# A hybrid decoder step: two projections take centred, unscaled tiles, and the norm's scale is multiplied in after them

**Trace summary.** One profiled execution on the slowest core, in us unless ns is written; L12 is line 12 of the kernel. 1 busy time (PEld: TensorE's weight loads), 2 busy tenths in 40 slices (PEclk: granted clock), 3 DMA queues, 4 the chain that ended last, 5 costly groups with the idle time before them and its releaser, 6 DMA issues.

```text
span 1676.8 us, 23634 instructions
## 1 busy us (share of the span) xinstructions
PE 1581.2 (94%) x8965; PEld 1371.5 (82%) x8965; DVE 1272.8 (76%) x1237; ACT 1052.6 (63%) x961; POOL 98.6 (6%) x155
## 2 busy tenths in 40 slices
PE   8899988899997999999999999999999999999991
PEld 7789977899996998887887887887887887887881
DVE  5786554467444656888888888889889889889887
ACT  4984243556334333777777777777777777777772
POOL 3105000011000011000000000000000000002001
PEclk9999998899998997999999999999999999999996
DMA  9747603498553543999999999999999999999991
GB/s 272 217 128 268 218 14 101 151 307 296 180 185 120 181 154 120 391 367 349 387 365 350 385 367 349 386 364 352 383 365 353 381 362 359 380 362 361 395 364 64
DMA packets 228401, 480.26 MB, mean 286 GB/s; under 512 B 9756, under 2 KB 69164, under 8 KB 228041
## 3 DMA queue, kind: packets, MB, share of 16 engines
q1 hardware_dynamic: 217000, 439.33, 73.6%
q0 software_dynamic: 11344, 40.12, 7.0%
HBM read 452.88 MB, written 26.77 MB: 286 GB/s over the span
## 4 chain that ended last, share of the span: by engine, by line
PE 88%; ACT 6%; DVE 4%; issue 1%; DMA 1%; DVEq 0%; SPq 0%; ACTq 0%; POOLq 0%
PE bank L1864 13%; PE bank L1865 13%; PE bank L1868 13%; PE bank L1893 11%; PE bank L355 6%; PE bank L364 6%; PE bank L356 6%; PE bank L1899 6%; ACT high L336 2%; PE bank L1623 1%; PE bank L1754 1%; PE bank L1760 1%; PE bank L1755 1%; PE bank L1644 1%; PE bank L1876 1%; DVE low L341 1%
## 5 line engine op out<-in xcount | busy, mean ns | idle before, releaser
L341 DVE TENSOR_TENSOR low<-raw,high 128x2048 fp32r<-128x2048 f32 x408 | 931.2, 2290 | 250.0 <-ACT high L336 249.8
L336 ACT ACTIVATE high<-raw 128x2048 fp32r<-128x2048 f32 x408 | 779.8, 1917 | 286.4 <-PE bank L1868 105.1
L1864 PE MATMUL bank<-high,xgh 128*128 128x512 f32 x896 | 359.7, 401 | 0.0
L1865 PE MATMUL bank<-high,xgl 128*128 128x512 f32 x896 | 355.5, 397 | 0.0
L355 PE MATMUL bank<-xh,high 128*128 128x264 f32 x864 | 231.6, 299 | 16.8 <-ACT xh L826 9.3
L1868 PE MATMUL bank<-low,xgh 128*128 128x512 f32 x896 | 246.0, 396 | 0.0
L356 PE MATMUL bank<-xl,high 128*128 128x264 f32 x864 | 225.1, 292 | 0.0
L1868 PEld LDWEIGHTS bank<-low,xgh 128*128 128x128 f32 x896 | 168.9, 189 | 41.4
L1864 PEld LDWEIGHTS bank<-high,xgh 128*128 128x128 f32 x896 | 169.6, 189 | 38.7
L1865 PEld LDWEIGHTS bank<-high,xgl 128*128 128x128 f32 x896 | 168.8, 188 | 38.8
L355 PEld LDWEIGHTS bank<-xh,high 128*128 128x128 f32 x864 | 169.7, 196 | 19.2 <-ACT xh L826 9.7
(11 more groups left out here) (371 smaller groups left out, 1475.5 us busy)
## 6 DMA issues: line engine op xcount, KB each, us to landing
raw<-in_moe_w_gu_dram SPq DMA_DIRECT2D x224, 1024.0 KB, 5.3
raw<-in_moe_w_down_dram SPq DMA_DIRECT2D x115, 1024.0 KB, 5.3
raw<-in_ffn_w_gu_dram SPq DMA_DIRECT2D x22, 1024.0 KB, 5.9
raw<-in_gdn_w_in_dram SPq DMA_DIRECT2D x16, 1024.0 KB, 8.9
tok<-zeros POOLq DMA_DIRECT2D x26, 512.0 KB, 18.1
raw<-in_sc_w_in_dram SPq DMA_DIRECT2D x12, 1024.0 KB, 5.1
raw<-in_ffn_w_down_dram SPq DMA_DIRECT2D x11, 1024.0 KB, 4.9
tok<-ysb SPq DMA_DIRECT2D x9, 512.0 KB, 6.0
```

What stands on the lines that cost most here:

```text
L336: eng.activation(high[:, n % SPLIT, :], raw[:, n % RAW, :], ACT.Copy).then_inc(high_ready, 1)
L341: eng.tensor_tensor(low[:, n % RAW, :], raw[:, n % RAW, :], high[:, n % SPLIT, :].bitcast(F32), ALU.subtract).then_inc(low_ready, 1)
L1864: pe.matmul(out, xgh[:, 4 * kh + k, :], wh[:, k, :], start=kh + k == 0, stop=False)
L1865: pe.matmul(out, xgl[:, 4 * kh + k, :], wh[:, k, :], start=False, stop=False)
```

**Old kernel.**

| | before |
|---|---|
| median of three runs | 1676.6 us |
| the profiled execution's own time | 1678.53 us |
| its span in the trace | 1676.8 us |
| TensorE busy in matmuls | 1581.2 us (94%) |
| VectorE busy | 1272.8 us (76%) |
| ScalarE busy | 1052.6 us (63%) |
| granted TensorE clock, mean | 0.97 |
| share of TensorE in the chain that ended last | 88% |

**Reference program.**

```python
def layer_norm(x, g, b):
    mu = jnp.mean(x, axis=-1, keepdims=True)
    var = jnp.mean(jnp.square(x - mu), axis=-1, keepdims=True)
    return (x - mu) * lax.rsqrt(var + LN_EPS) * g + b

def swiglu(x, w_gu, w_down):                       # w_gu: 1024 x 5632
    gate, up = jnp.split(x @ w_gu, 2, axis=-1)
    return (jax.nn.silu(gate) * up) @ w_down

def shortconv_mixer(x, buf, w_in, conv_w, w_out):  # w_in: 1024 x 3072
    b_gate, c_gate, h = jnp.split(x @ w_in, 3, axis=-1)
    conv, new_buf = causal_dwconv(c_gate * h, buf, conv_w)
    return (b_gate * conv) @ w_out, new_buf

# layer 0:  h = LN(ALPHA*h + gdn(h));        h = LN(ALPHA*h + swiglu(h))
# layer 1:  h = LN(ALPHA*h + shortconv(h));  h = LN(ALPHA*h + experts(h))
```

**Modification.** The projections behind the two norms read tiles that are centred and multiplied by the norm's gain `g`, but not by the inverse deviation. As a result leaves PSUM, it is multiplied by the inverse deviation, `rstd`, which depends on the token (column) alone. The norm's bias goes into two more columns of the activation tiles (WIDE = 266, where `rstd` holds 1.0), so its projection comes out as column N of the result; Silu, Identity or `scalar_tensor_tensor` add it from there. The first slot behind a norm (`first_slot`) goes tile by tile through the products with `xh`, then through those with `xl`; the sums of squares follow it on TensorE. The sums for the mean are taken in part inside the last slot ahead of the norm. The scaled and shifted `xres`, which the next residual needs, is formed later, two tiles after each pair of slots (`norm_scale`, `norm_shift`).

```diff
+WIDE = N + 2
@@ TensorE
+        def first_slot(pe, n, b, l):
+            ...
+            for k in range(KT):
+                pe.wait_ge(xh_ready, halves_base(l) + k + 2)
+                for t in range(2):
+                    f = slice(128 * t, 128 * t + 128)
+                    pe.matmul(bank[b + t][:, 0:WIDE], wh[:, k, f], xhb[:, k, :], start=k == 0, stop=False)
+                    pe.matmul(bank[b + t][:, 0:WIDE], wl[:, k, f], xhb[:, k, :], start=False, stop=False)
+            for k in range(KT):
+                pe.wait_ge(xl_ready, halves_base(l) + k + 2)
+                for t in range(2):
+                    f = slice(128 * t, 128 * t + 128)
+                    last = pe.matmul(bank[b + t][:, 0:WIDE], wh[:, k, f], xlb[:, k, :], start=False, stop=k == KT - 1)
+            last.then_inc(slot_used, 1)
...
+            def mean_sums(l, first, end):
+                for k in range(first, end):
+                    pe.wait_ge(res_ready, 8 * l + k + 1)
+                    last = pe.matmul(bank[4][:, 0:N], ones[:, :], xres[:, k, :], start=k == 0, stop=k == KT - 1)
...
-                dense_slot(pe, n, 2 * (n % 2), xh, xl, out_arrives if n == OUT0 else None)
+                dense_slot(pe, n, 2 * (n % 2), xh, xl, out_arrives if n == OUT0 else None,
+                           half=(lambda: mean_sums(0, 0, 6)) if n == GU0 - 1 else None)
+            mean_sums(0, 6, KT)
...
-            layer_norm(0)
-            pe.wait_ge(xh_ready, 24)
-            pe.wait_ge(xl_ready, 24)
             for i in range(FF // 256):
+                if i == 1:
+                    pe.wait_ge(var_inv, 1)
                 if i >= 2:
-                    pe.wait_ge(gate_silu, 2 * (i - 1))
+                    pe.wait_ge(gate_scaled, 2 * (i - 1))
                     pe.wait_ge(h_ready, 2 * (i - 1))
...
-                dense_slot(pe, GU0 + 2 * i, 4 * (i % 2), xh, xl)
+                if i == 0:
+                    first_slot(pe, GU0, 0, 0)
+                    variance_sums(0)
+                else:
+                    dense_slot(pe, GU0 + 2 * i, 4 * (i % 2), xhb, xlb)
...
+                if n == SCI0 - 1:          # the last slot of the down projection
+                    pe.wait_ge(low_ready, n + 1)
+                    for d in range(KT):
+                        ...
+                        last.then_inc(down_psum if d < KT - 1 else slot_used, 1)
+                        if d == KT - 2:
+                            pe.wait_ge(res_ready, 8 + 5)
+                            mean_sums(1, 0, 5)
+                    continue
...
-            pe.wait_ge(res_ready, 16)
-            layer_norm(1)
+            mean_sums(1, 5, KT)
@@ ScalarE
+            def norm_halves(l):
+                act.activation(xhb[:, :, N:WIDE], vecs[:, :, 4 + l:5 + l].to_broadcast([128, KT, 2]), ACT.Copy).then_inc(xh_ready, 1)
+                for k in range(KT):
+                    act.wait_ge(xc_ready, 8 * l + k + 1)
+                    act.activation(xh[:, k, :], xres[:, k, :], ACT.Copy, scale=vecs[:, k, l:l + 1]).then_inc(xh_ready, 1)
+                for k in range(KT):
+                    act.activation(lnsq[:, k, :], xres[:, k, :], ACT.Square).then_inc(lnsq_ready, 1)
...
+                for t in range(2):
+                    act.wait_ge(gate_scaled, 2 * i + t + 1)
+                    g = sg[:, 2 * (i % 2) + t, :]
+                    act.activation(g[:, 0:N], g[:, 0:N], ACT.Silu, bias=g[:, N:N + 1]).then_inc(gate_silu, 1)
...
+                if i < KT // 2:
+                    norm_shift(0, 2 * i)
+                    norm_shift(0, 2 * i + 1)
@@ VectorE
+            def norm_halves(l):
+                ...
+                dve.wait_ge(xh_ready, halves_base(l) + 1)
+                dve.tensor_tensor(xlb[:, :, N:WIDE], vecs[:, :, 4 + l:5 + l].to_broadcast([128, KT, 2]),
+                                  xhb[:, :, N:WIDE].bitcast(F32), ALU.subtract).then_inc(xl_ready, 1)
+                step(dve.memset(rstd[:, N:WIDE], 1.0))
+                dve.wait_ge(mean_psum, l + 1)
                 step(dve.tensor_scalar(mu[:, :], bank[4][:, 0:N], 1.0 / D, None, ALU.mult))
                 step.wait()
                 for k in range(KT):
                     dve.tensor_tensor(xres[:, k, :], xres[:, k, :], mu[:, :], ALU.subtract).then_inc(xc_ready, 1)
                 for k in range(KT):
+                    dve.wait_ge(xh_ready, halves_base(l) + k + 2)
+                    dve.scalar_tensor_tensor(xl[:, k, :], xres[:, k, :], vecs[:, k, l:l + 1], xh[:, k, :].bitcast(F32),
+                                             ALU.mult, ALU.subtract).then_inc(xl_ready, 1)
...
+            norm_halves(0)
+            split_low(dve, GU0 - 1 + SPLIT)
+            dve.wait_ge(var_root, 1)
             for i in range(FF // 256):
                 n = GU0 + 2 * i
                 dve.wait_ge(slot_used, n + 1)
+                for t in range(2):
+                    dve.tensor_tensor(sg[:, 2 * (i % 2) + t, :], bank[4 * (i % 2) + t][:, 0:WIDE], rstd[:, :], ALU.mult)\
+                        .then_inc(gate_scaled, 1)
                 split_low(dve, n + SPLIT)
                 dve.wait_ge(slot_used, n + 2)
...
-                    dve.tensor_tensor(hf[:, r, :], sg[:, r, :], bank[4 * (i % 2) + 2 + t][:, 0:N], ALU.mult).then_inc(h_ready, 1)
+                    step(dve.tensor_tensor(hf[:, r, :], bank[4 * (i % 2) + 2 + t][:, 0:WIDE], rstd[:, :], ALU.mult))
+                step.wait()
+                for t in range(2):
+                    dve.wait_ge(gate_silu, 2 * i + t + 1)
+                    r = 2 * (i % 2) + t
+                    dve.scalar_tensor_tensor(hf[:, r, 0:N], hf[:, r, 0:N], hf[:, r, N:N + 1], sg[:, r, 0:N], ALU.add, ALU.mult)\
+                        .then_inc(h_ready, 1)
...
                 split_low(dve, n + 1 + SPLIT)
+                if i < KT // 2:
+                    norm_scale(0, 2 * i)
+                    norm_scale(0, 2 * i + 1)
```

More of the change, by code:

```diff
@@ L107, in hybrid_step @@
         xs_at = cursor[0]
-        xh = place("xh", [128, KT, N], F32R)
-        xl = place("xl", [128, KT, N], F32R)
+        xhb = place("xhb", [128, KT, WIDE], F32R)
+        xlb = place("xlb", [128, KT, WIDE], F32R)
+        xh, xl = xhb[:, :, 0:N], xlb[:, :, 0:N]
         utail = place("utail", [128, QT, 11])
@@ L180, in hybrid_step @@
         sc = place("sc", [128, KT, N], at=region + 9 * D)
-        cc = place("cc", [128, 4, N], at=region + 18 * D)
-        sy = place("sy", [128, 4, N], at=region + 23 * D)
+        cc = place("cc", [128, 4, WIDE], at=region + 18 * D)
+        sy = place("sy", [128, 4, WIDE], at=region + 23 * D)
+        sx = place("sx", [128, 4, WIDE], at=region + 78 * D)
         yh = place("yh", [128, KT, N], F32R, at=region + 28 * D)
@@ L342, in split_low, with dense_slot @@
                               ALU.subtract).then_inc(low_ready, 1)
-        def dense_slot(pe, n, b, act_h, act_l, arrive=None, between=None):
+        def first_slot(pe, n, b, l):
+            wh = high[:, n % SPLIT, :].rearrange("p (k f) -> p k f", k=KT)
+            wl = low[:, n % RAW, :].rearrange("p (k f) -> p k f", k=KT)
+            pe.wait_ge(high_ready, n + 1)
+            pe.wait_ge(low_ready, n + 1)
[11 more added lines that the diff above has]
+            last.then_inc(slot_used, 1)
+        def dense_slot(pe, n, b, act_h, act_l, arrive=None, between=None, half=None):
             wh = high[:, n % SPLIT, :].rearrange("p (k f) -> p k f", k=KT)
@@ L360, in dense_slot @@
                     pe.wait_ge(low_ready, n + 1)
+                elif half is not None:
+                    half()
                 for k in range(KT):
@@ L365, in dense_slot, with halves_base @@
             last.then_inc(slot_used, 1)
+        def halves_base(l):
+            return 16 + 9 * l
         def row_bank(tt, h):
@@ L537, in _ @@
             pool.wait_ge(gate_out, 80)
-            pool.wait_ge(x_new, 8)
+            pool.wait_ge(mean_psum, 1)
             def load_state(h):
@@ L805, in _, with norm_scale @@
                 split_high(act, n + SPLIT)
-            def layer_norm(l, split):
-                act.preload_act_table_set("natural_log")
+            def norm_halves(l):
+                act.activation(xhb[:, :, N:WIDE], vecs[:, :, 4 + l:5 + l].to_broadcast([128, KT, 2]), ACT.Copy).then_inc(xh_ready, 1)
                 for k in range(KT):
                     act.wait_ge(xc_ready, 8 * l + k + 1)
+                    act.activation(xh[:, k, :], xres[:, k, :], ACT.Copy, scale=vecs[:, k, l:l + 1]).then_inc(xh_ready, 1)
+                for k in range(KT):
                     act.activation(lnsq[:, k, :], xres[:, k, :], ACT.Square).then_inc(lnsq_ready, 1)
+            def norm_scale(l):
+                act.preload_act_table_set("natural_log")
                 act.wait_ge(var_psum, l + 1)
@@ L814, in layer_norm @@
                 act.wait_ge(var_inv, l + 1)
[L815 to L828, removed]
+                act.activation(rstd[:, 0:N], rvar[:, :], ACT.Exp, scale=-0.5).then_inc(var_root, 1)
```

(147 more changed lines are left out.)

30 lines of the change are left out of this document (17 added, 13 removed).

**Forecast.** TensorE alone was taken to bound the kernel where the change acts. About 24 us saved at the two norms, less 1.5 us for wider tiles and 1 us for each of two waits, net 20.5 us, gave 1656 us, range 1649 to 1663.

**Outcome.** Change in run time: +0.76%.

The kernel became slower: a median of 1688.11 us (1686.58 to 1690.28, four runs) beside 1677.17 us before (1676.0 to 1677.8, four runs), a ratio of 1.0076 (1.0053 to 1.0098). The forecast was 1656 us. The profiled execution took 1688.79 us, with a span of 1686.7 us. The kernel before spreads by itself: in 31 more executions it took from 1668.1 us (mean granted clock 0.974) to 1679.6 us (0.969).

A forecast was written before the change was run, and what follows sets the result against it.

The forecast's parts named there:

- gives 3.5 us back: Behind the norms: 1.5 us for wider tiles, and 1 us each ahead of the down projection and the convolution's output.
- The saving at the norms: Each norm, to the end of the first slot behind it, falls from about 30.5 to 18.7 us; 24 us for both.
- ScalarE's weight split ahead of the bias column: Between the last slot and the first one behind a norm: 1.92 us, for which the bias column waits.
- the 4.5 us foreseen: Between the last slot and the first behind a norm: ScalarE's weight split, five short passes and hand-overs, 4.5 us in all.
- The low clock foreseen for the first slot: In the first slot behind each norm: perhaps 1.5 us more on top of its 6 us.
- VectorE's six added passes: In each pair of slots of 11.7 us: 2.7 us more, about 10.9 us of VectorE work, which just fits.
- The added waits at the two ends: An extra VectorE pass ahead of the down projection and of the convolution's output, costing 1 us each.
- The wider tiles: Two columns more in 34 slots of 48 matmuls: 0.8% of 5.8 us each, 1.5 us.
- the way to the other side: VectorE 2 us beyond TensorE in all 15 pairs, norms' gain half lost to the clock: about 1695 us; slower 0.03.

**Why the prediction was wrong.**

It said that the change saves about 24 us at the two norms, gives 3.5 us back, and that VectorE's added passes just fit into TensorE's time, so that the kernel takes 1656 us. It took 1688.11 us.

1. The saving at the norms came, in the size foreseen. The first norm with the slot of weights behind it fell from 30.0 to 13.7 us; less the 2.7 us that the sums for the mean now take inside the slot ahead, 13.6 us are saved. (That slot ended only 0.7 us later than before, as the stages ahead, which the change does not touch, were 2.0 us shorter in this execution.) The down projection with the second norm and its first slot fell by 10.4 us. Together that is 24.0 us. ScalarE's weight split ahead of the bias column was as foreseen, and the first projection starts 3.9 us behind the last slot, for the 4.5 us foreseen. The low clock foreseen for the first slot, at 1.5 us, came at one norm of the two: at the second, 15 matmuls took 0.22 us each at a granted clock of 0.50, and the slot took 7.7 us; at the first all followed at 0.12 to 0.13 us, and it took 6.15 us.

2. The step that failed is that VectorE's six added passes, with about 10.9 us of work in a pair of slots of 11.7 us, just fit and so cost nothing. The sum was fair: in a pair of 13.88 us VectorE was busy for 10.1 us and idle for 2.45 and 1.37 us, both times until ScalarE had split weights. But the limit is the order of dependences, not a sum of busy time. Before, ScalarE took Silu straight from PSUM and went on to split weights while VectorE updated the recurrent state. The change lets VectorE scale the gate first, in its queue behind that update, and ScalarE's Silu and weight split wait for it. So the work of both engines goes around in one ring: 13.88 us for a pair in place of TensorE's 11.72 us. The first norm's deferred scale and shift sit in the same ring and add 3.7 us to a pair, though they cost VectorE 1.0 us, and the copies behind them held TensorE for 8.7 us. The rest of the gate and up projection took 163.5 us in place of 126.6 us: 37 us lost. This is the main cause, and it is shown. With Silu reading PSUM directly (VectorE's two passes kept, on other data, and the gate's scale and bias left out) five pairs fell from 13.88 to 11.34 us and the kernel took 1667.31 us. With the first norm's scale and shift moved to the down projection alone it took 1670.96 us. With that and the gate scaled ahead of the state's update, the same work in another order, pairs took 11.84 us and the kernel 1656.28 us, 0.9889 (0.9858 to 0.992) of the time before. The Trainium skill, PSUM — Partial Sum Buffer, section Engine vs sequencer instructions, says that the queues of ScalarE and VectorE are strictly first in, first out. The trace agrees: the gate pass starts at 395.65 us, as the state's update (from 393.54 us, 2.19 us long) ends.

3. The added waits at the two ends were put at 1 us each. TensorE waited for 10.0 us ahead of the down projection (1.8 us before; this wait is part of the 37 us) and for 9.1 us ahead of the convolution's output projection (0.9 us before). The extra passes are only a small part of the first: with the gate scaled ahead of the state's update it was 2.7 us. TensorE holds finished results in two sets of banks and so can run ahead of the ring; what VectorE is behind by then falls due at the next stage. In the convolution TensorE showed no gap up to 600 us, while VectorE's pairs took 12.6 us and its last four slots 6.2 us each. With the second norm's scale and shift moved behind these pairs they took 11.74 us and the wait fell to 5.7 us. Which part of those 5.7 us is owed to the extra passes was not tried.

4. The wider tiles cost what was said, and a little more: a pair paced by TensorE takes 11.84 us for 11.72 us, 1.0% for the 0.8% of columns, which makes 2 us over 34 slots.

5. The prediction named VectorE held beyond TensorE's time as the way to the other side, at 2 us in each pair. That size was met in the pairs with the state's update (13.88 less 11.72 is 2.16 us). What was wrong is that a slower kernel was given 3 chances in 100, because the sum of busy time fitted.

6. The stages behind the change took 12.3 us less, and the forecast had nothing on them: the output projection and router 6.5 us, the experts 5.8 us. The first goes with the clock: over that stretch the mean granted clock was 0.79 before and 0.91 after. One step of it, the 48 matmuls that gather the experts' tokens, took 13.36 us at 0.50 before and 8.48 us at 1.00 after; with only the first norm's scale and shift moved it had 0.50 and 13.37 us again, so the change alone does not decide it. In the experts nearly all of the 5.8 us lies in their down products, whose code is the same in both kernels: these matmuls were busy for 404.2 us before and for 398.5 us after. What makes them shorter was not tried and stays open. Without these 12.3 us the loss of 9.9 us between the two profiled spans would have been 22.2 us.

**What to carry to other kernels.**

Before an operation on one in-order engine is put ahead of another engine's, write down the round that the two then make, from one iteration's pass to the same pass of the next, with its hand-overs, and compare its length with the pace of the engine that should be the limit; two engines at 77% and 63% busy can still be the limit together. Then look at what stands in the queue ahead of the new operation: here eight passes, 2.19 us together, that nobody waited for at once stood ahead of two that everybody waited for, and exchanging them, with the deferred scale of the first norm out of the way, turned a loss of 0.8% into a gain of 1.1%. Deferred work is only free where the queues that take it have slack in every round, and its buffers can be refilled in time.

**What the runs showed of the hardware.**

A gap on TensorE cost a second price behind it: behind 4.5 us without a matmul the granted clock was 0.52 from 310 to 317 us, so that this one stall took some 3 us more from the slot behind it (matmuls of 0.22 us for 0.12 us). In the wait of 9.1 us ahead of the convolution's output projection (607.2 to 616.3 us) it fell, and it was still 0.50 at 627 us. Shorter pauses went either way. Ahead of the second norm's first slot TensorE paused for 1.4 and 2.6 us; in the kernel after, the clock then was 0.50 from 532 to 535 us, and with the gate scaled ahead of the state's update and both norms' scale and shift moved, the same two pauses left it at 1.00.

Loading and storing 0.5 MB of state for each head took a median of 4.3 to 5.6 us for a transfer where it ran beside the gate and up projection, and 6.9 to 7.5 us (up to 9.0 us) where it was moved into the down projection. That made a place that had looked idle (VectorE busy for 14.84 of 40 us) the wrong one.
